# Every other early U block with the high and low parts of x in one product

## The edit

Odd blocks of the first 64 call `project_in_halves` instead of `project_in`. VectorE adds the two halves of such a block from PSUM into SBUF (`sum_and_low`) ahead of the low part that it makes at that place, and raises a new semaphore, `early_summed`. ScalarE waits for it and takes the GELU of an odd block in place in SBUF; TensorE waits for it, instead of the GELU, before it reuses an odd block's bank. Even blocks stay as they were.

```diff
+                u = bank(4 + k % 4, 0, SEQ)
+                if k % 2 == 1:
+                    a.wait_ge(early_summed, (k + 1) // 2)
+                    u = activations_of(k)
+                a.activation(activations_of(k), u, ACT.Gelu_apprx_tanh).then_inc(gelu_ready, 1)
-                a.activation(activations_of(k), bank(4 + k % 4, 0, SEQ), ACT.Gelu_apprx_tanh).then_inc(gelu_ready, 1)
...
                     if k % OF_ROUND < 4:
                         query_copied(it, k % OF_ROUND)
+                    elif k % 2 == 1:
+                        pe.wait_ge(early_summed, (k - 3) // 2)
                     else:
                         pe.wait_ge(gelu_ready, k - 3)
-                    project_in(piece_u(k), bank(4 + k % 4, 0, SEQ))
+                    if k % 2 == 1:
+                        project_in_halves(piece_u(k), 4 + k % 4)
+                    else:
+                        project_in(piece_u(k), bank(4 + k % 4, 0, SEQ))
...
+            def sum_and_low(k):
+
+                p = piece_u(k)
+                if k % 2 == 1:
+                    v.wait_ge(slot_done[p.slot], p.done)
+                    v.tensor_reduce(activations_of(k), bank(4 + k % 4).rearrange("p (h t) -> p t h", h=2), AX.X, ALU.add).then_inc(early_summed, 1)
+                ahead(p)
...
-                ahead(u[0])
+                sum_and_low(it * OF_ROUND + 0)
```

More of the change, by code:

```diff
@@ L527, in build @@
         gelu_ready, coef_ready = sem("gelu_ready"), sem("coef_ready")
+        early_summed = sem("early_summed")
         angle_ready, rope_ready, lamdot_ready, lamexp_ready = (
@@ L2052, in _ @@
                 chain.step(ins)
-                ahead(u[0])
+                sum_and_low(it * OF_ROUND + 0)
                 chain.wait()
                 next_eight(tiles[0:3])
-                ahead(u[1])
+                sum_and_low(it * OF_ROUND + 1)
                 next_eight(tiles[3:6])
-                ahead(u[2])
+                sum_and_low(it * OF_ROUND + 2)
                 next_eight(tiles[6:8]).then_inc(sc_used, 1)
-                ahead(u[3])
+                sum_and_low(it * OF_ROUND + 3)
                 v.wait_ge(sc_used, it + 1)
@@ L2064, in _ @@
                 chain.step(ins)
-                ahead(u[4])
+                sum_and_low(it * OF_ROUND + 4)
                 chain.wait()
@@ L2068, in _ @@
                     v.max_index(places(idxu, b, q, 1), places(top1, b, q, 1), rest_of(b, q))
-                ahead(u[5])
+                sum_and_low(it * OF_ROUND + 5)
                 for b, q in tiles[4:8]:
@@ L2074, in _ @@
                                            top4[:, :, 1, :].unsqueeze(2).to_broadcast([PARTS, 4, 16, 16]), ALU.add))
-                ahead(u[6])
+                sum_and_low(it * OF_ROUND + 6)
                 chain.wait()
@@ L2080, in _ @@
                 chain.step(ins)
-                ahead(u[7])
+                sum_and_low(it * OF_ROUND + 7)
                 chain.wait()
@@ L2086, in _ @@
                     if m == 1:
-                        ahead(u[8])
+                        sum_and_low(it * OF_ROUND + 8)
                 chain.step(ins)
-                ahead(u[9])
+                sum_and_low(it * OF_ROUND + 9)
                 chain.wait()
@@ L2093, in _ @@
                 chain.step(ins)
-                ahead(u[10])
+                sum_and_low(it * OF_ROUND + 10)
                 chain.wait()
@@ L2106, in _ @@
                 ins.then_inc(shifted_ready, 1)
-                ahead(u[11])
+                sum_and_low(it * OF_ROUND + 11)
                 chain.wait()
@@ L2112, in _ @@
                     chain.step(v.tensor_tensor(eqs4, digits3.unsqueeze(3).to_broadcast([PARTS, 4, 16, 16]), iota16, ALU.is_equal))
-                    ahead(u[12 + 2 * n])
+                    sum_and_low(it * OF_ROUND + 12 + 2 * n)
                     chain.wait()
@@ L2116, in _ @@
                     if n == 0:
-                        ahead(u[13])
+                        sum_and_low(it * OF_ROUND + 13)
                     chain.wait()
@@ L2137, in _ @@
                 v.tensor_copy(extra_weight[:, of_round], slot_weight[:, 1, heads].rearrange("p (n q) -> p n q", q=SPREAD)).then_inc(chosen_ready, 1)
-                ahead(u[15])
+                sum_and_low(it * OF_ROUND + 15)
             def weigh(j, it=0):
```

## The computation

```python
def peer(xn, w_q, sub_keys, u_tab, v_tab):
    t = xn.reshape(-1, d)
    q = (t @ w_q).reshape(n_tok, PEER_HEADS, 2, PEER_HALF)
    sc = jnp.einsum("thpk,hpnk->thpn", q, sub_keys).astype(jnp.float32)
    s_top, i_top = lax.top_k(sc, PEER_TOPK)
    cand = s_top[:, :, 0, :, None] + s_top[:, :, 1, None, :]
    cand_idx = i_top[:, :, 0, :, None] * PEER_NKEYS + i_top[:, :, 1, None, :]
    best, pos = lax.top_k(cand.reshape(n_tok, PEER_HEADS, kk), PEER_TOPK)
    idx = jnp.take_along_axis(cand_idx.reshape(n_tok, PEER_HEADS, kk), pos, axis=-1)
    g = jax.nn.softmax(best, axis=-1).astype(xn.dtype)
    ...
        act = jax.nn.gelu(jnp.einsum("phkd,pd->phk", u_tab[ib], tb))
        return jnp.einsum("phk,phkd->pd", gb * act, v_tab[ib])
```

## The kernel as it stood

| what | before |
|---|---|
| median of three runs | 1638.59 us (1638.2 to 1638.82) |
| the profiled execution, its span | 1639.54 us, 1637.7 us |
| TensorE, VectorE, ScalarE busy in the span | 99%, 78%, 57% |
| the chain that ended last, TensorE's and VectorE's share | 82%, 6% |
| busy in 344 to 404 us: TensorE, VectorE, ScalarE | 60.00, 50.79, 31.23 us |
| granted TensorE clock there | 1.00 |
| VectorE idle before a low part, waiting for ScalarE's high part, 346.3 to 391.3 us | 0.35, 0.34 and 0.52 us |
| VectorE idle before the round's first maxima, at 346.3 us | 3.19 us |
| adding two halves of 128 x 256 (L2009, the queries) | 0.682 us |
| ScalarE's copy of the third round's third following query (L986) starts | 397.04 us |

### Its profile

How to read it: one execution, slowest core, us unless ns; L and a number is a source line. 1 busy time by engine, 2 the same in 40 slices (tenths; PEclk the granted TensorE clock), 3 DMA queues, 4 the chain that set the end, 5 groups by cost and what they waited for, 6 DMA issues and landing times.

```text
span 1637.7 us, 29003 instructions
## 1 busy us (share of the span) xinstructions
PE 1617.2 (99%) x10027; PEld 1437.5 (88%) x10027; DVE 1273.7 (78%) x2416; ACT 925.9 (57%) x1571; POOL 317.9 (19%) x193
## 2 busy tenths in 40 slices
PE   9999999999999999999999999999999999999998
PEld 8999899999988888888888888988888888788886
DVE  7888878987988887666666667678777876687777
ACT  5776655455566665555555555665555545555554
POOL 1000002878788880000000000010000000000000
PEclk9999999999999999999999999999999999999999
DMA  7766766776777775777777786446666654356663
GB/s 237 237 233 228 257 196 190 174 177 168 186 176 162 162 166 167 219 220 220 220 219 219 220 256 207 148 136 191 186 190 188 208 149 147 118 179 185 188 188 107
DMA packets 126803, 312.09 MB, mean 191 GB/s; under 512 B 35200, under 2 KB 53376, under 8 KB 126336
## 3 DMA queue, kind: packets, MB, share of 16 engines
q1 hardware_dynamic: 101664, 296.02, 59.3%
q0 software_dynamic: 23328, 9.52, 4.7%
q10 hardware_dynamic: 1728, 5.45, 1.0%
HBM read 298.78 MB, written 11.62 MB: 190 GB/s over the span
## 4 chain that ended last, share of the span: by engine, by line
PE 82%; issue 7%; DVE 6%; DMA 2%; ACT 2%; POOL 0%; POOLq 0%; DVEq 0%; SPq 0%; ACTq 0%
PE ps L1293 16%; PE ps L1323 9%; PE ps L1325 9%; PE ps L1327 9%; PE ps L1295 8%; PE ps L1273 8%; PE ps L1275 8%; PE ps L1274 8%; PE ps L1439 2%; PE ps L1306 1%; DVE low L1747 1%; DVE held_low L1747 1%; DVE arena L1816 0%; PE ps L1414 0%; DMA raw<-in_w_query 0%
## 5 line engine op out<-in xcount | busy, mean ns | idle before, releaser
L1747 DVE TENSOR_TENSOR low<-raw,high 128x1024 fp32r<-128x1024 f32 (+1 forms) x516 | 621.4, 1210 | 126.4 <-ACT high L869 124.7
L869 ACT ACTIVATE high<-raw 128x1024 fp32r<-128x1024 f32 (+1 forms) x517 | 538.6, 1045 | 271.9 <-PE ps L1275 134.5
L1293 PE MATMUL ps<-x_parts,high 128*128 128x512 f32 x1184 | 423.1, 400 | 0.0
L1273 PE MATMUL ps<-x_parts,low 128*128 128x256 f32 x1328 | 377.9, 285 | 0.9 <-DVE x_parts L1863 0.9
L1274 PE MATMUL ps<-x_parts,high 128*128 128x256 f32 x1328 | 375.7, 283 | 0.0
L1275 PE MATMUL ps<-x_parts,high 128*128 128x256 f32 x1328 | 375.7, 283 | 0.0
L1295 PE MATMUL ps<-x_parts,low 128*128 128x256 f32 x1184 | 332.3, 281 | 0.0
L793 POOL DMA_INDIRECT routed<-h_tok,subln x128 | 255.4, 1995 | 121.5 <-DVE h_tok L2137 67.4
L1293 PEld LDWEIGHTS ps<-x_parts,high 128*128 128x128 f32 x1184 | 222.5, 188 | 53.0
L1273 PEld LDWEIGHTS ps<-x_parts,low 128*128 128x128 f32 x1328 | 254.8, 192 | 2.7 <-issue 1.0
L1274 PEld LDWEIGHTS ps<-x_parts,high 128*128 128x128 f32 x1328 | 254.8, 192 | 0.0
(11 more groups left out here) (363 smaller groups left out, 1779.9 us busy)
## 6 DMA issues: line engine op xcount, KB each, us to landing
raw<-in_u_tab SPq DMA_DIRECT2D x128, 512.0 KB
raw<-in_v_tab SPq DMA_DIRECT2D x128, 512.0 KB
raw<-in_ffn_in SPq DMA_DIRECT2D x88, 512.0 KB
raw<-in_w_mix SPq DMA_DIRECT2D x56, 512.0 KB
raw<-in_ffn_out SPq DMA_DIRECT2D x44, 512.0 KB
routed<-arena POOLq DMA_DIRECT2D x18, 512.0 KB, 4.2
h_tok<-routed SPq DMA_DIRECT2D x128, 72.0 KB, 3.4
raw<-in_w_query SPq DMA_DIRECT2D x16, 512.0 KB
```

The lines of the kernel that those rows point to most:

```text
L869: a.activation(w_high(p, 0, n), cols(raw, p, 0, n), ACT.Copy).then_inc(slot_high[p.slot], 1)
L1273: pe.matmul(dst, left[1], right[0], start=start, stop=False)
L1293: pe.matmul(bank(b).rearrange("p (h t) -> p h t", h=2), cols(high, p, k * PARTS, PARTS), both[:, :, k, :], start=(k == 0), stop=False)
L1747: v.tensor_tensor(w_low(p, 0, n), cols(raw, p, 0, n), w_high(p, 0, n).bitcast(F32), ALU.subtract).then_inc(slot_low[p.slot], 1)
```

## Forecast, written ahead of the run

The prediction took TensorE to bound the kernel, busy for 99% of the span. Its terms, -1.7 + 3 x 0.9 + 4, made +5 us: 1643.5 us, range 1638.5 to 1647.

## On the chip

The edit cost 0.53% of the run time.

The changed kernel takes 1647.4 us, median of four executions (1645.44 to 1648.76), against 1638.53 us: a ratio of 1.0053, 95% interval 1.0040 to 1.0065. It is slower by 8.9 us, and its executions lie further apart here (3.3 us, before 0.6; over the 24 executions beside the first experiments the kernel before spread by 3.3 us too). The profiled execution took 1645.44 us, the fastest of the four, and spans 1643.6 us.

The account below looks back on a forecast made before the run.

Parts of the forecast that it names:

- the bank is free when the GELU ends: Before a round's fourth query: TensorE wants the bank at 396.5 us, but block 15's GELU ends at 398.0.
- The lateness: VectorE before a round's last block: seven sums of about 0.6 us, less 1.2 us of filled waits, make it 2.9 us late.
- The gain: TensorE, wide products in 32 odd blocks: 0.354 us a step instead of 0.360, 0.05 us a block, about 1.7 us saved.
- The long stall: TensorE before the second pair, after the last round: waits for block 63's GELU, 2 to 4.5 us, counted as 4.
- the short ones: TensorE before the fourth query in three rounds: waits of 0 to 1.5 us for the GELU, counted as 0.9 each.
- The table load: ScalarE, before the GELU of a round's last block: 1.28 us, delaying the GELU if it comes after the wait.

Follow-up runs that it names:

- the first experiments: Four edits of the changed kernel: each round's last block back, 1638.2 us; only block 63 back, 1642.82; last sums earlier, 1641.1; 30 unused product calls before second pair, 1648.89.

## Afterwards

### Why the prediction was right in direction and too small in size

**The main cause: TensorE waits for a GELU that now stands behind a late sum.** The sum of each round's last block stands on VectorE behind the whole tail of the routing work, and the GELU of that block stands behind the sum, with a table load. TensorE waits for this GELU 1.93, 1.02 and 1.01 us in three rounds and 3.99 us before the second pair of the later blocks, 7.95 us in all. With the last block of each round alone put back to three products the kernel took 1638.2 us against 1637.96 before, and 1647.45 with the change: the whole loss hangs on four of the 32 blocks.

**Part of the wait was not needed.** The prediction took it that the bank is free when the GELU ends, and at these four places the code still waits for that. But the GELU of an odd block works in SBUF now, and the sum before it is what frees the bank. TensorE stood from 455.1 to 459.08 us before the second pair. The bank of the pair's first block was free from 449.5 us and its low part ready at 452.75; the bank of its second block was free at 457.2. In the rounds the low part of the fourth query ended 0.7 us before the GELU (277.76 against 278.43 us in the first), so there no more than that could be saved. No run has these waits on the sum, so what the change would take then is not shown.

**VectorE's load is no price by itself, but it is part of the stalls.** The prediction said that the sums of seven other blocks make VectorE 2.9 us late at the round's last block, and that the GELU comes late with it. The lateness is there: measured from the round's first maxima it is 2.4 us. Where nothing waits behind it, it is harmless: with 28 sums kept and only the last block of each round back, nothing was lost. With all 32 sums kept, and the last one of each round only moved ahead of the last reduction, the kernel took 1641.1 us, 6.3 us less than the change on the same work. So the place of that one sum decides. Taking 2.4 us off each wait would, as an estimate, leave 1.6 us of the long one and nothing of the short ones; no run separates the lateness from the place.

**The gain was right, and small.** The prediction took 0.05 us a block from the spacing of products. With seven wide blocks in a round and no stall in it, a round took 59.01 us instead of 59.38, which is 0.053 us a block, 1.7 us for all 32. Wide products stream the same columns; only the spacing between products shrinks, 0.354 us a step instead of 0.360.

**The long stall was right, partly by luck, and the short ones under.** Before the second pair the forecast was 4 us and TensorE waited 3.99. The forecast's own times (the last block's sum at 455, its GELU's end at 457.3, the bank wanted at 452.8) give 4.5, with a lateness 0.5 us too long, so that the close hit is in part luck. In the three rounds the forecast was 0.9 us each, worked out for the third round, 2.7 in all, and they measured 3.96. The stalls of 1.02 and 1.01 us are near it. In the round that ends with the first of the three, ScalarE's copy of the scores stands behind a table load of 1.28 us for the GELU: it starts 2.9 us after the score products (226.11 less 223.20) and 2.0 us after them in the next round (286.31 less 284.32), so VectorE starts its round 0.9 us later, and the stall at its end is 0.9 us longer. Each short stall also cost about 0.2 us more than its wait: a round with a wait of 1.01 us took 60.20 us, and 59.38 less the gain of 0.42 plus the wait is 59.97.

**The table load does come after the wait.** The prediction left open whether the GELU's table load comes before or after the wait for the sum. It comes after: the load starts at 457.32 us, as the sum ends, and takes 1.28 us, a third of the long stall. The Trainium skill, page "ScalarE: Activation LUTs", section "What ACT_TABLE_LOAD costs", gives 1283 ns for it, and the trace agrees; the drain of about 1380 ns that the page adds for a switch does not show here, as the GELU starts at 458.61 us, right behind the load.

**The missing term is TensorE's clock.** The sum counted the stalls and nothing behind them. After the wait of 4.0 us the granted clock fell, to 0.66 in the mean of 460 to 464 us and, in a second profile of the unedited change, to 0.50, which is the 1.2 GHz level, and steps started 0.64 us apart instead of 0.354. The second pair took 7.24 and 8.20 us in two profiles, and 5.65 us when 3.5 us of unused products filled the same stall; with those the kernel took 1643.91 us instead of 1647.45. The Trainium skill, page "TensorE: Matmul & The Clock Gate", section "HAM oscillation — how this bites in real kernels", has the mechanism, a wait between bursts of matmuls after which the next burst begins at the low clock; the trace agrees, with steps of 0.64 us right behind the stall.

**The sum again.** Forecast: 1.7 us gained, 2.7 and 4 lost, +5 us, 1643.5. Measured in the stretch of the rounds and pairs: 1.7 gained, 3.96 and 3.99 waited, about 0.7 at the three restarts, 1.6 by the clock in that profile, +8.6 of the 8.9 us found there; in the second profile, with 8.0 waited and 2.6 by the clock, 9.6 of 9.9. The step that failed is that the sum let a stall cost its length and no more: 1.6 and 2.6 us of slow clock behind the long one and 0.7 us of restarts behind the short ones were put at nothing, and the short stalls were under-sized by 1.3 us. The range ended at 1647, just under the measured 1647.4, because no stall was given a cost beyond itself.

### What to carry to other kernels

Where a helper engine takes over a step that frees another engine's buffer, look at each place in its order by itself: an average of spare time says nothing about the one place where the new step stands behind a long run of other work, and that one place can cost more than all the others gain. When a step that frees a buffer moves, move every wait on that buffer with it: here two waits went on asking for the GELU after the sum had taken its place. Ask also what else stands before the event waited for, a table load for instance, and what the engine that bounds the kernel does right behind a long wait: here it ran at a lower clock. Before costing a merged product, read the spacing of starts and not the durations: the durations of pipelined products (0.28, 0.28 and 0.28 against 0.40 and 0.28 us) promise 0.16 us a step where 0.007 are to be had.

### What the runs showed of the hardware that was not expected

- TensorE's granted clock stayed at 1.00 in the stretches of 4 us around waits of 1.0 to 1.9 us, each after tens of us of unbroken products, and fell after a wait of 4.0 us. In the two profiles of the change the pair of blocks behind that wait lost 1.6 and 2.6 us, so the same stall can cost different amounts. With 3.5 us of unused products run in the stall, and 0.66 us of waiting left, the clock stayed at 1.00.
- The spread of the executions is not explained. The changed kernel's spread by 3.3 us (1645.44 to 1648.76) in the first measurement and by 7.7 us (1645.48 to 1653.2) in the second; the kernel before by 0.6, 3.3 and 2.7 us in 4, 24 and 11 executions. With the clock kept up by the unused products they spread by 3.0 us, and by 4.1 us with twice as many. That the clock's fall widens the spread is not shown.
- A 128 x 128 float32 product of the program is two products in the trace (60 for 30 calls of the unused one), about 0.115 us each.
